# Hybrid diffusion layer on 8 cores: the two band masks of mixer A made by GpSimd instead of VectorE

## The diff under test

The multiplication of `P` by mixer A's mask moves from VectorE's program to GpSimd's. It counts on a semaphore of its own (`s_mkA`); mixer B's multiplications stay on VectorE and count on `s_mkB`. GpSimd makes the masks of block n in iteration `it`, after `rope_gain(it + 1)` and ahead of the loads that it issues in that iteration.

```diff
-MASKED = [sum(f[5] is not None for f in FLAT[:g]) for g in range(len(FLAT) + 1)]
+MASKED = {kind: [sum(f[5] is not None and f[2] == kind for f in FLAT[:g]) for g in range(len(FLAT) + 1)] for kind in "AB"}
...
-                        pool.wait_ge(s_mk, MASKED[g + 1])
+                        pool.wait_ge(s_mkB, MASKED["B"][g + 1])
...
+            def mask_a(G):
+                pool.wait_ge(s_P, G + 1)
+                pool.wait_ge(d_maskA, 16)
+                p = P[:, G % RP, :].rearrange("p (h i) -> p h i", h=8)
+                extra = FLAT[G][5]
+                e.tensor_tensor(p, p, maskA[:, extra:extra + 1, :].to_broadcast([128, 8, 128]), ALU.mult).then_inc(s_mkA, 1)
...
                 if it + 1 < NX:
                     rope_gain(it + 1)
+                n = it - LAG
+                if 0 <= n < NT:
+                    for G in range(G0[n], G0[n + 1]):
+                        if FLAT[G][2] == "A" and FLAT[G][5] is not None:
+                            mask_a(G)
...
-                    pe.wait_ge(s_mk, MASKED[G + 1])
+                    pe.wait_ge(s_mkA if kind == "A" else s_mkB, MASKED[kind][G + 1])
...
             def mask(G):
-                n, i, kind, _, _, extra = FLAT[G]
+                n, _, _, _, _, extra = FLAT[G]
                 dve.wait_ge(s_P, G + 1)
-                p = P[:, G % RP, :]
-                if kind == "A":
-                    dve.wait_ge(d_maskA, 16)
-                    p = p.rearrange("p (h i) -> p h i", h=8)
-                    e.tensor_tensor(p, p, maskA[:, extra:extra + 1, :].to_broadcast([128, 8, 128]), ALU.mult).then_inc(s_mk, 1)
-                else:
-                    v = _version(n)
-                    dve.wait_ge(s_eb, VER0[v] + extra + 1)
-                    e.tensor_tensor(p, p, ebias[:, extra, :], ALU.mult).then_inc(s_mk, 1)
+                v = _version(n)
+                dve.wait_ge(s_eb, VER0[v] + extra + 1)
+                e.tensor_tensor(P[:, G % RP, :], P[:, G % RP, :], ebias[:, extra, :], ALU.mult).then_inc(s_mkB, 1)
...
-                        if FLAT[G][5] is not None:
+                        if FLAT[G][2] == "B" and FLAT[G][5] is not None:
                             mask(G)
```

More of the change, by code:

```diff
@@ L415, in build @@
                                                                      sem("s_rope"), sem("s_raw"), sem("s_red"), sem("s_qk"), sem("s_acc"))
-        s_eQX, s_eQY, s_mk, s_den, s_rcp, s_oA, s_oB = (sem("s_eQX"), sem("s_eQY"), sem("s_mk"), sem("s_den"), sem("s_rcp"),
+        s_eQX, s_eQY, s_mkB, s_den, s_rcp, s_oA, s_oB = (sem("s_eQX"), sem("s_eQY"), sem("s_mkB"), sem("s_den"), sem("s_rcp"),
                                                        sem("s_oA"), sem("s_oB"))
@@ L419, in build @@
         s_xn2, s_xn2T, s_hid, s_y1, s_y = sem("s_xn2"), sem("s_xn2T"), sem("s_hid"), sem("s_y1"), sem("s_y")
-        s_vone, s_rg = sem("s_vone"), sem("s_rg")
+        s_vone, s_rg, s_mkA = sem("s_vone"), sem("s_rg"), sem("s_mkA")
         NB = NT // 4
```

## The program it belongs to

```python
def _band_mask(S):
    ...
    return (np.abs(kpos - qpos) <= A_WINDOW) & (kpos >= 0) & (kpos < S)

def _window_gqa_latent(q, k, v, k_ctx, v_ctx, sink):
    ...
    s_loc = jnp.einsum('bnqkgd,bnjkd->bnkgqj', qb, kb).astype(jnp.float32) * scale
    s_loc = jnp.where(mask, s_loc, -jnp.inf)
    s_ctx = jnp.einsum('bnqkgd,bjkd->bnkgqj', qb, k_ctx).astype(jnp.float32) * scale
    ...
    p = jax.nn.softmax(jnp.concatenate([s_loc, s_ctx, sink_col], axis=-1), axis=-1)

def _neighbourhood_latent(q, k, v, k_ctx, v_ctx, rpb):
    ...
    s_loc = jnp.einsum('bnqhd,bnjhd->bnhqj', qb, kg).astype(jnp.float32) * scale + bias
    s_loc = jnp.where(jnp.asarray(mask)[:, None], s_loc, -jnp.inf)

# per layer
h = _modulate(_rms_norm(x, norm1_g[l]), sh1, sc1)
o_a = _window_gqa_latent(q_a, k_a, v_a, k_ac, v_ac, sink_a[l])
o_b = _neighbourhood_latent(q_b, k_b, v_b, k_bc, v_bc, rpb_b[l])
x_new = x + g1 * _merge(o_a, o_b, on_a[l], on_b[l], w_out[l])
x_new = x_new + g2 * _swiglu(h2, w_gate[l], w_up[l], w_down[l])
```

## The kernel as it stood

| | before |
|---|---|
| median of 3 runs (us) | 1893.67 |
| lowest, highest (us) | 1893.59, 1895.09 |
| the profiled execution (us) | 1893.82 |
| its span on the slowest core (us) | 1892.3 |
| TensorE matmul busy | 1719.2 us (91%) |
| VectorE busy | 932.1 us (49%) |
| ScalarE busy | 795.0 us (42%) |
| GpSimd busy | 64.6 us (3%) |
| VectorE's multiplications by mixer A's mask (line 1237) | 62, 42.9 us in all |
| busy us in the 100 us from 600 to 700 | TensorE 88.03, ScalarE 80.48, VectorE 73.54, GpSimd 4.79 |

### One profiled run, no edit

The page is one execution under the profiler, slowest core; times in us unless marked ns, Lnnn a source line. Parts: engine busy times, 40 slices in busy tenths (PEclk is TensorE's granted clock), DMA queues, the critical chain, the costliest instruction groups (busy, mean ns, idle before and its releaser), DMA issues.

```text
span 1892.3 us, 34416 instructions; the slowest of 8 cores (1879.5 to 1892.3 us)
## 1 busy us (share of the span) xinstructions
PE 1719.2 (91%) x12538; PEld 849.3 (45%) x12538; DVE 932.1 (49%) x1673; ACT 795.0 (42%) x1356; POOL 64.6 (3%) x81
## 2 busy tenths in 40 slices
PE   5796788888888888887699999999999999999999
PEld 2443444444444444444444444444444444444444
DVE  1266788868867777776533233232323333333222
ACT  2366778867768877877732010110101101011010
POOL 1000000000000000000110000000000000000000
PEclk8898999999999999998799999999999999999999
DMA  9854433323124321119883301203011030210201
GB/s 286 284 147 103 110 104 115 116 70 115 71 71 107 91 71 59 49 59 169 167 165 81 111 24 64 70 1 123 12 67 67 1 123 12 78 56 12 78 1 67
DMA packets 61476, 169.11 MB, mean 89 GB/s; under 512 B 5504, under 2 KB 22528, under 8 KB 60288
## 3 DMA queue, kind: packets, MB, share of 16 engines
q1 hardware_dynamic: 42752, 144.04, 22.0%
q0 software_dynamic: 18560, 22.87, 8.3%
HBM read 156.21 MB, written 33.55 MB: 100 GB/s over the span
## 4 chain that ended last, share of the span: by engine, by line
PE 63%; ACT 11%; issue 10%; DVE 10%; DMA 4%; SPq 1%; DVEq 0%; ACTq 0%; POOLq 0%
PE p_po L929 16%; PE p_pss L911 16%; PE p_pss L906 16%; ACT t_P L1133 5%; PE p_fb L742 5%; PE p_fb L707 4%; PE p_po L854 2%; DMA t_stage<-w_mod 2%; PE p_pss L663 1%; DVE t_P L1241 1%; PE p_pss L827 1%; ACT t_raw L992 1%; DVE t_T L1187 1%; ACT t_junk L1024 1%; DVE t_xnT L1172 1%
## 5 line engine op out<-in xcount | busy, mean ns | idle before, releaser
L1148 ACT ACTIVATE t_sg<-p_pss 128x512 f32<-128x512 f32 x176 | 105.1, 597 | 779.9 <-PE p_pss L906 764.5
L1133 ACT ACTIVATE t_P<-p_pss 128x1024 bf16<-128x1024 f32 x378 | 380.0, 1018 | 114.8 <-PE p_pss L833 56.5
L911 PE MATMUL p_pss<-t_xn2T,t_wu 128*128 128x512 bf16 x1408 | 334.2, 380 | 4.2 <-DVE t_actT L1492 4.2
L906 PE MATMUL p_pss<-t_xn2T,t_wg 128*128 128x512 bf16 x1408 | 332.6, 379 | 0.0
L1492 DVE TENSOR_TENSOR t_actT<-p_pss,t_sg 128x512 bf16<-128x512 f32 x176 | 121.7, 692 | 409.8 <-PE p_pss L911 403.3
L929 PE MATMUL p_po<-t_wd,t_actT 128*128 128x512 bf16 x1408 | 305.2, 379 | 0.0
L707 PE MATMUL p_fb<-t_w_in_bf,t_xnT 128*128 128x512 bf16 (+1 forms) x1168 | 267.4, 364 | 3.0 <-ACT t_raw L992 1.3
L911 PEld LDWEIGHTS p_pss<-t_xn2T,t_wu 128*128 128x128 bf16 x1408 | 138.0, 98 | 171.5 <-issue 6.3
L929 PEld LDWEIGHTS p_po<-t_wd,t_actT 128*128 128x128 bf16 x1408 | 137.7, 98 | 166.1
L906 PEld LDWEIGHTS p_pss<-t_xn2T,t_wg 128*128 128x128 bf16 x1408 | 136.5, 98 | 159.1
L1503 DVE TENSOR_TENSOR t_tmp<-p_po,t_g_bc 128x512 f32<-128x512 f32 x64 | 44.3, 692 | 212.5 <-PE p_po L929 212.5
(11 more groups left out here) (149 smaller groups left out, 1503.7 us busy)
## 6 DMA issues: line engine op xcount, KB each, us to landing
t_stage<-w_mod SPq DMA_DIRECT2D x24, 1024.0 KB, 9.3
t_xt<-x SPq DMA_DIRECT2D x32, 512.0 KB, 4.2
t_xres<-x SPq DMA_DIRECT2D x32, 512.0 KB, 3.5
xs_scratch<-t_xres SPq DMA_DIRECT2D x32, 512.0 KB, 2.6
t_xin<-xs_scratch SPq DMA_DIRECT2D x32, 512.0 KB, 4.4
t_xrs<-xs_scratch SPq DMA_DIRECT2D x32, 512.0 KB, 3.7
out<-t_xrs SPq DMA_DIRECT2D x32, 512.0 KB, 2.6
t_wf<-w_in SPq DMA_DIRECT2D x8, 1152.0 KB, 20.8
```

What stands on the lines that cost most here:

```text
L906: mm = e.matmul(pg[J % 2], wg[g][:, k, jj * 128:(jj + 1) * 128], xn2T[blk % 2][:, k, :], start=(k == 0), stop=(k == 7))
L911: mm = e.matmul(pu[J % 2], wu[g][:, k, jj * 128:(jj + 1) * 128], xn2T[blk % 2][:, k, :], start=(k == 0), stop=(k == 7))
L1133: e.activation(P[:, G % RP, :], pss[G % 2][:], AF.Exp).then_inc(s_P, 1)
L1148: e.activation(sg[:], pg[J % 2], AF.Silu).then_inc(s_sg, 1)
```

## A guess before measuring

TensorE, ScalarE and VectorE were taken to bound the attention stage by turns. Half of 1 us gained, 0.9 and 0.3 us lost make 0.7 us over 30 iterations, about 20 us: 1913 us, range 1886 to 1945 (slower 0.69).

## Timing with the edit

The edit cost 2.1% of the run time.

The changed kernel takes 1934.99 us (median of 4 runs, 1933.53 to 1937.4) against 1894.38 us for the kernel before in the same session: a ratio of 1.0211, 95% interval 1.0199 to 1.0224, or 40.6 us. It is slower, as forecast, but by twice the 20 us that were forecast. Now and then an execution of any kernel shows a lower granted clock on a die and takes longer; ratios and intervals leave such executions out, and so the times of the experiments are given as ratios to the kernel before on the same chip.

The account below looks back on a forecast made before the run.

Parts of the forecast that it names:

- The bottleneck and the critical mask: Attention stage: TensorE, ScalarE, VectorE busy most of 24 us; first mask has over 3 us until values due, second has not.
- 0.9 us per block lost at the second mask: Second mask on GpSimd, at most 3 us: values 0.6 to 1.2 us later, holding back TensorE's scores and projections behind them.
- the slack of 2.2 us: Second mask: from its exponential's end at 604.6 to TensorE taking the values at 606.8; 1 us if TensorE comes earlier.
- 0.5 us per block gained: Mixer B's normalisation and merge on VectorE, freed of masks: TensorE's waits shrink, at most 1 us per iteration, half counted.
- The way to the other side: GpSimd takes 2.2 us or less, disturbs nobody; 1 us per iteration stays for 30 iterations, ending near 1870 us; faster 0.19.
- 0.3 us per block lost to the engines' holding each other up: GpSimd's mask beside VectorE's rotary products: one waits, pushing mixer A's normalisation and later masks, 0.3 us per iteration.
- the sum: Per iteration: up to 1 us gained, half counted; 0.9 us lost at second mask, 0.3 us between engines: 0.7 us lost.

## Review

### Why the prediction was right in direction and wrong in size

Forecast were +20 us: 15 us gained, 27 us lost at the second mask, 9 us lost because GpSimd and VectorE hold each other up. Measured were +40.6 us. **The main cause is the second mask of each block**: GpSimd takes 2.15 us for it where VectorE took 0.69, and TensorE, which runs its program in order, stands idle for 1.7 to 1.9 us per block ahead of the values made from it. This makes a steady loss of 28 to 30 us over the stage, of which 13 us come with a lower granted clock of TensorE after the idle time. Another 12 us are lost in one place, where weight loads behind the masks in GpSimd's program run into bias tiles. With only the first mask on GpSimd and the second back on VectorE the kernel took 1.0012 of the time before (0.9996 to 1.0027).

- *The bottleneck and the critical mask: right.* The prediction said that the first mask has slack and the second has not. TensorE waited for GpSimd's masks 30 times, 54.0 us in all, and only one of these waits, of 0.95 us at 920.2 us, was for a first mask.
- *0.9 us per block lost at the second mask, by late values: the size came out, in part by luck; what follows from the wait was left out.* GpSimd was faster than estimated (2.13 us, not 2.7), but the slack of 2.2 us from the exponential to the values was read from one block, and in every other block it was 0.94 us. The values came 0.26 and 1.5 us later by turns, 0.9 in the mean: the two errors cancel. The loss was some 1.2 us per block all the same: the changed kernel was 29.7 us behind at block 26, against 4.2 us ahead when GpSimd multiplied one head of eight only.
- *0.5 us per block gained, 15 us in all: two to four times too large.* TensorE's waits for VectorE's normalisation and merge, 28.1 us from 200 to 850 us, were really removed, but ScalarE was next: with one head of eight masked TensorE's waits for exponentials grew from 12.1 to 18.6 us in that time, and 17.8 us for a copy were added. What was left was 3 to 8 us over the stage, and 7.4 us of the whole time when the loads were moved as well. The way to the other side was mis-added too: 1 us for 30 iterations gives 1864 us, not 1870. Its first condition, 2.2 us or less on GpSimd, came true, and the kernel was slower.
- *0.3 us per block lost to the engines' holding each other up: wrong.* The effect is there and large: VectorE's rotary product takes 2.4 us beside the mask instead of 0.69. But VectorE starts it 1.5 us earlier, as the mask and the merge are out of its way. With GpSimd as late but filling a tile for most of that time instead of reading two, the product was back at 0.69 us and the kernel still took 1.0189 of the time before, 28.6 us behind at block 26. The Trainium skill (SBUF — State Buffer, Who interferes with whom) says that a VectorE instruction with two SBUF inputs contends with a GpSimd instruction that reads SBUF, and not with one that only writes it. The traces agree: 2395 ns beside the product, 685 ns beside the fill.
- *The failed step: the sum put at nothing what the moved masks set off elsewhere, the loads behind them and TensorE's clock.* It treated GpSimd as an engine that only multiplies. Five weight loads now waited for the masks of block 28, went out 23 us ahead of the bias tiles of block 30 instead of 44 us, and ScalarE waited up to 12.4 us for those tiles: 11.8 us lost in one block. With these loads put ahead of the masks, and nothing else changed, the kernel took 1.0138 instead of 1.0211 of the time before, and that block was 21.7 us long instead of 32.3. The sum also took a wait of TensorE for its length alone. After idle times of 1.3 to 1.9 us the granted clock often fell to half for 3.4 us, and its mean from 200 to 840 us was 0.96 over the 8 cores instead of 0.99. When TensorE repeated matmuls in the wait, the clock was 0.98, the values were as late as ever, and 13 of the 30 us came back.

Added up with the measured sizes, by how far the changed kernel is behind along the stage (in the mean over the cores): 27.7 us up to block 28, in which the gain of some 3 to 8 us is already taken off, and 11.8 us at block 29, are 39.5 us, against 40.6 us measured.

What stays open: how much of the steady half that isn't the clock's is the values themselves, and how much is mixer A's normalisation behind them, which comes later too. It is also not shown why the granted clock fell in some blocks and not in others with nearly the same idle times.

### What to carry to other kernels

Work moved to an idle engine must be weighed by its latency at the place where the next engine needs it, not by the busy time that it frees: the first mask, with 3 us of slack, cost nothing steady at 2.1 us, and the second, with 0.9 to 2.2 us of slack by turns, cost 30 us. Look at more than one iteration for that slack. Look also at what else stands in the idle engine's program: a load that is put off by a wait can meet another load in the queue far from the change. And where TensorE waits in small pieces, look at its granted clock beside the wait, as the slower matmuls behind it can cost nearly as much again (13 of 30 us here).

### What the runs showed of the hardware that was not expected

- Idle times of TensorE of 1.70 and 1.47 us, with some 5 us of mostly busy time between them, were followed by 3.4 us at half clock (0.56 and 0.59 in the mean of two stretches of 2 us). Two blocks later idle times of 1.70 and 1.33 us, as far apart, were followed by no fall. The kernel before had idle times of 1.17 and 1.20 us in the first of these blocks and stayed at 1.00.
- A VectorE product of two SBUF tiles was stretched from 0.69 to as much as 2.61 us by one GpSimd product, and ended 0.55 us after it. GpSimd itself hardly suffered: 2.11 to 2.38 us over all 62 masks.
- A GpSimd fill of 2048 bf16 elements per partition took 1.85 us and left VectorE alone.
